# Differential attention: the accumulator is copied to SBUF before the two maps are subtracted

**Profile.** One profiled execution on the slowest core, in us unless ns is written; L12 is line 12 of the kernel. 1 busy time (PEld: TensorE's weight loads), 2 busy tenths in 40 slices (PEclk: granted clock), 3 DMA queues, 4 the chain that ended last, 5 costly groups with the idle time before them and its releaser, 6 DMA issues.

```text
span 2182.1 us, 38057 instructions; the slowest of 8 cores (2154.9 to 2182.1 us)
## 1 busy us (share of the span) xinstructions
PE 1894.9 (87%) x14835; PEld 1160.8 (53%) x15016; DVE 776.7 (36%) x1522; ACT 482.0 (22%) x764; POOL 192.2 (9%) x242
## 2 busy tenths in 40 slices
PE   1468589889889889688879999999999999999995
PEld 1334267567567567467745544545454454545442
DVE  2733322432432442422341243241523414143348
ACT  2722233444444443400230000000000000000004
POOL 0010110221221110010000000000000000000000
PEclk9998799999999999789979999999999999999998
DMA  6764563663663661889045435434452544345204
GB/s 162 236 60 41 50 82 47 73 70 47 73 69 49 71 74 32 205 121 131 1 78 78 59 58 78 78 55 62 78 75 48 73 78 71 47 78 78 39 1 174
DMA packets 278198, 167.77 MB, mean 77 GB/s; under 512 B 137905, under 2 KB 266929, under 8 KB 273144
## 3 DMA queue, kind: packets, MB, share of 16 engines
q0 software_dynamic: 248368, 114.06, 42.1%
q1 hardware_dynamic: 29656, 51.26, 7.6%
HBM read 257.89 MB, written 21.45 MB: 128 GB/s over the span
## 4 chain that ended last, share of the span: by engine, by line
PE 78%; DVE 9%; issue 5%; DMA 4%; ACT 2%; DVEq 1%; another core or an unknown queue 0%; SPq 0%; ACTq 0%; POOLq 0%
PE score L692 16%; PE score L695 16%; PE bank L711 14%; PE bank L511 7%; PE bank L594 3%; PE bank L662 3%; PE score L662 2%; PE bank L485 2%; PE bank L495 2%; DMA xs<-xin 2%; PE score L557 2%; PE score L426 2%; PE bank L426 2%; PE bank L621 2%; DVE hres L1193 1%
## 5 line engine op out<-in xcount | busy, mean ns | idle before, releaser
L692 PE MATMUL score<-n2T,wgu 128*128 128x512 bf16 (+1 forms) x2078 | 363.7, 326 | 5.0 <-issue 1.9
L695 PE MATMUL score<-n2T,wgu 128*128 128x512 bf16 (+1 forms) x2068 | 362.3, 325 | 2.3
L711 PE MATMUL bank<-wd,actT 128*128 128x512 bf16 x1551 | 342.5, 379 | 12.8 <-DVE hres L1193 7.3
L1193 DVE TENSOR_TENSOR hres<-bank,hres 128x512 f32<-128x512 f32 x396 | 271.3, 691 | 69.8 <-PE bank L711 69.0
L1169 DVE TENSOR_TENSOR actT<-score,sgt 128x512 bf16<-128x512 f32 x132 | 73.7, 558 | 622.0 <-ACT sgt L887 622.0
L692 PEld LDWEIGHTS score<-n2T,wgu 128*128 128x128 bf16 x2112 | 178.8, 98 | 176.3 <-issue 5.5
L695 PEld LDWEIGHTS score<-n2T,wgu 128*128 128x128 bf16 x2112 | 178.8, 98 | 166.2
L887 ACT ACTIVATE sgt<-score 128x512 f32<-128x512 f32 x132 | 64.7, 490 | 903.1 <-PE score L695 903.1
L711 PEld LDWEIGHTS bank<-wd,actT 128*128 128x128 bf16 x1584 | 153.8, 98 | 198.4 <-issue 14.9
L833 ACT ACTIVATE pt<-score,cols 128x1024 bf16<-128x1024 f32 x128 | 141.6, 1113 | 211.2 <-PE score L557 104.0
L511 PEld LDWEIGHTS bank<-w,xO 128*128 128x128 bf16 x2048 | 118.3, 98 | 13.2 <-issue 3.5
(11 more groups left out here) (222 smaller groups left out, 1767.0 us busy)
## 6 DMA issues: line engine op xcount, KB each, us to landing
wgu<-w_gate POOLq DMA_DIRECT2D x22, 1024.0 KB, 9.5
wgu<-w_up POOLq DMA_DIRECT2D x22, 1024.0 KB, 13.6
wd<-w_down POOLq DMA_DIRECT2D x11, 2048.0 KB, 12.8
xs<-xin SPq DMA_DIRECT2D x17, 1024.0 KB, 9.0
w<-w_in POOLq DMA_DIRECT2D x32, 512.0 KB, 7.9
y<-hres SPq DMA_DIRECT2D x9, 1024.0 KB, 3.9
ktm<-ck POOLq DMA_DIRECT2D x16, 512.0 KB, 6.8
vc<-cv POOLq DMA_DIRECT2D x16, 512.0 KB, 10.9
```

What stands on the lines that cost most here:

```text
L692: mm = pe.matmul(bkf(bA)[:, 0:n], lhsT=wgu[pair % 2][:, c, 0, sub * 128:(sub + 1) * 128], rhs=n2T[:, c, c0:c0 + n], start=(c == 0), stop=( ...
L695: mm = pe.matmul(bkf(bB)[:, 0:n], lhsT=wgu[pair % 2][:, c, 1, sub * 128:(sub + 1) * 128], rhs=n2T[:, c, c0:c0 + n], start=(c == 0), stop=( ...
L711: mm = pe.matmul(bkf(b), lhsT=actT[g % 2][:, i, tt * 128:(tt + 1) * 128], rhs=wd[g % 2][:, i, cb * 512:(cb + 1) * 512], start=(i == 0), st ...
L1193: dve.tensor_tensor(out=hv, in0=bkf(b), in1=hv, op=ALU.add).then_inc(free[b], 1)
```

**Starting point.**

| what | value |
|---|---|
| time, median of 3 runs | 2181.66 us |
| profiled execution, its own time | 2183.14 us |
| its span, slowest core | 2182.1 us |
| TensorE busy, whole span | 1894.9 us (87%) |
| VectorE busy, whole span | 776.7 us (36%) |
| stretch of the attention, 305 to 945 us: TensorE busy | 551.04 us of 640 |
| same stretch: VectorE busy | 234.28 us |
| same stretch: ScalarE busy | 268.81 us |
| same stretch: granted TensorE clock | 0.95 |

**Computes.**

```python
logits = (jnp.einsum('bqhmd,bkhmd->bhmqk', q, k2).astype(jnp.float32) * ATT_SCALE
          + bias[None, :, None].astype(jnp.float32))
logits = jnp.where(mask, logits, NEG_INF)
a = jax.nn.softmax(logits, axis=-1)
wts = a[:, :, 0] - lam * a[:, :, 1]
o = jnp.einsum('bhqk,bkhe->bqhe', wts.astype(v.dtype), v)
o = _rmsnorm(o, g_subln, SUBLN_EPS) * (1.0 - lambda_init)
```

**Modification.**

`difference` runs once for each tile of each head, 72 times. It now first copies the 258 columns of the accumulator from PSUM to a new SBUF tile, osb, and counts s_ow on that copy. Reciprocal, weight and sum read osb; the multiplication and the addition are one instruction, scalar_tensor_tensor. There is one osb for all tiles. A buffer of another stage, stateT, gets a fixed address to make room.

```diff
     wbuf = sb("wdiff", [128, 9, 128], F32)
+    osb = sb("osb", [128, 258], F32)
...
-    stateT = sb("stateT", [128, 2, 8, 16], F32)
+    stateT = sb("stateT", [128, 2, 8, 16], F32, 38 * K)
...
         def difference(h, t):
 
             b, nf = use[("O", h, t)]
-            o, s_ = bkf(b), sm[:, h % 2, :, :]
+            o, s_ = osb, sm[:, h % 2, :, :]
             dve.wait_ge(full[b], nf)
+            dve.tensor_copy(out=o[:, :], in_=bkf(b)[:, 0:258]).then_inc(s_ow, 1)
+            dve.wait_ge(s_ow, 9 * h + t + 1)
             dv = rc[:, h % 2, t, :]
             mark(dve.reciprocal(out=dv, in_=o[:, 0:258].rearrange("p (m c) -> p m c", c=129)[:, :, 128]))
             mark(dve.scalar_tensor_tensor(out=cw[:, t:t + 1], in0=o[:, 128:129], scalar=cols[:, C_NEGLAM:C_NEGLAM + 1], in1=dv[:, 1:2], op0=ALU.mult, op1=ALU.mult))
             if h:
                 dve.wait_ge(s_ob, h)
-            mark(dve.tensor_scalar(out=wbuf[:, t, :], in0=o[:, 129:257], scalar1=cw[:, t:t + 1], scalar2=None, op0=ALU.mult))
-            dve.tensor_tensor(out=wbuf[:, t, :], in0=o[:, 0:128], in1=wbuf[:, t, :], op=ALU.add).then_inc(s_ow, 1)
-            dve.wait_ge(s_ow, 9 * h + t + 1)
+            mark(dve.scalar_tensor_tensor(out=wbuf[:, t, :], in0=o[:, 129:257], scalar=cw[:, t:t + 1], in1=o[:, 0:128], op0=ALU.mult, op1=ALU.add))
             dve.scalar_tensor_tensor(out=sqj[:], in0=wbuf[:, t, :], scalar=dv[:, 0:1], in1=wbuf[:, t, :], op0=ALU.mult, op1=ALU.mult, accum_out=s_[:, 0, t:t + 1]).then_inc(s_ssq, 1)
             dve.wait_ge(s_ssq, 9 * h + t + 1)
```

**Outcome.** Run time went down by 0.65%.

| what | before | after |
|---|---|---|
| time, runs compared (three before, two after) | 2178.46 to 2182.77 us | 2167.66 and 2168.11 us |
| ratio, with its 95% interval | | 0.9935 [0.9911, 0.9959] |
| span of the profiled execution, slowest core | 2182.1 us | 2167.1 us |
| mean of the 8 cores' spans | 2168.4 us | 2157.4 us |
| attention of core 4, first to last reciprocal | 612.8 us | 600.8 us |

The account below looks back on a forecast made before the run. TensorE was taken to set the attention's pace, waiting mostly for VectorE to release the second accumulator. 14 us gained less 1 us lost gave 13 us off 2181.66 us: 2168 us, range 2154 to 2182 us.

Parts of the forecast that it names:

- Total and direction: Whole kernel: faster by 13 us, 0.6% of 2181.66 us, to 2168 us; chance of within 2% put at 0.97.
- The costs of the instructions: VectorE, each tile: about 0.85 us removed; copy 0.42 us, sum 0.35 us and gaps add 0.97 us, 0.12 us more.
- What the waits give: TensorE's attention waits for both accumulators: 24 waits, each 0.87 us shorter, 21 us, counted at two thirds, 14 us.
- What the longer queue costs: VectorE works 9 us longer, nearly all in idle time; 1 us lost at the late copies ending a head.
- The strongest way to the other side: Freed waits return before the next scores or head's end; VectorE's 9 us of added work show in full: 2190 us.

**Why the prediction was right, and where its terms were not.**

**The cause of the measured gain is the earlier release of the second accumulator.** With every instruction of the change kept, and only the release moved from the copy back to the weighted sum, the kernel took 1.0044 [1.0015, 1.0073] of the time before, against 0.9935 with the change. TensorE's wait for the accumulators was 41.4 us in the one and 13.3 us in the other, and the attention of core 4 took 626.0 and 600.8 us.

**Total and direction: right.** 2168 us was predicted; 2167.66 and 2168.11 us were measured, against 2178.46 to 2182.77 us before. So exact a hit is luck in part: the gain was sized 8 us too small and the loss 8 us too small, and the two errors cancel.

**The costs of the instructions: right.** 0.42 us was put down for the copy, and it took 0.427 us. The fused sum was put at 0.35 us and took 0.352 us. A tile was to take 0.12 us longer, and takes 2.18 us in place of 2.05 us. The second accumulator was to be free 0.87 us sooner; it is free after 2.61 us in place of 3.46 us, 0.85 us sooner. The copy was taken from an addition over 256 columns that the profile of the kernel before showed. The Trainium skill, "VectorE: DVE Perf Modes", in its section on the TRN2 errata, has for a float32 addition of N columns the formula (N + 151)/0.96 ns; for 258 columns that gives an estimate of 426 ns, and the copy's row shows 427 ns, though it is a copy and not an addition.

**What the waits give: mis-sized.** 24 waits of 0.87 us were counted at two thirds, 14 us, for the reason that some are shorter than 0.87 us. Only one of them was (0.44 us, on core 2 of the kernel before); the other 23 had lasted 0.91 us or longer. They gave all of it: 35.2 us became 13.3 us, so 22 us.

**What the longer queue costs: mis-sized.** 1 us was put down for it, at the late copies at the end of a head, on the ground that nearly all of VectorE's added work falls into its idle time. That row did grow by only 0.6 us (15.9 to 16.5 us). But two other rows of waits took back about 9 us: that for the copy of k rose from 0.2 to 6.4 us, that for the exponentials behind the bias addition from 2.5 to 4.9 us. The bias addition and the copy of k stand behind the pair in VectorE's one queue. At the copy of k, which the projections wait for, the queue ends 0.27 us later, and TensorE arrives 0.85 us sooner, so that the two miss each other by 1.1 us more than before, in 6 places. The wait for the exponentials grows mostly by the longer queue alone: it was 4.2 us, and that for the copy of k 0.2 us, when only the release was moved back behind the sum. With the sum of squares left out for the second tile of each pair and for tile 8, which shortens the queue behind the release and leaves the release alone, these two rows fell from 11.3 to 6.1 us, and the attention of core 4 went from 600.8 to 596.1 us.

**The strongest way to the other side: its mechanism is there, its size isn't.** It said that the freed waits would come back in front of the next scores or at the end of a head, behind the same VectorE queue, with 2190 us. They do come back, by about 40% (9 of 22 us), though mostly in front of the next projection. Where VectorE's queue is lengthened further, they come back in full: with the same copy, but a multiplication and an addition in place of the fused sum, the kernel took 1.0049 [1.0033, 1.0065], slower than before by some 11 us: the wait for the accumulators was 21.2 us, 13.5 us less than before, and the three rows behind the queue 19 us more. So the change needs both its parts, the copy for the release and the fused sum to pay for the copy. Whether a fused sum would gain without any copy wasn't tried.

**Reading SBUF in place of PSUM is not the gain.** The multiplication took 350 ns from PSUM, and from the copy 318 ns on average and 286 ns in the median, the reciprocal 170 and 166 ns, and the copy itself costs 427 ns. The Trainium skill says in "VectorE: DVE Perf Modes", section "Rules for kernel authors", that work on a matmul's output may copy PSUM to SBUF first if many operations follow. By these rows 30 to 64 ns for an instruction of 128 columns would not pay for 427 ns; the copy pays here by what it releases. For chained operations the same section advises to minimize their number, but also not to try to fuse for performance. The runs agree with the first and not with the second: one fused sum of 0.352 us in place of 0.318 + 0.10 + 0.292 = 0.71 us, with the gap between the two, is the difference between 0.9935 and 1.0049.

**Where the time lies.** The attention of core 4, from the first to the last reciprocal, went from 612.8 to 600.8 us, and TensorE's waits in it from 75.6 to 62.0 us. Of the slowest core of each profiled execution, 2182.1 and 2167.1 us, the attention fell by 18.7 us, from 619.5 to 600.8 us. The waits in it fell by 15.1 us. The prediction had no term for TensorE's clock, and that is most of the rest: at a granted clock of 0.96 before and 0.97 after, the lower clock took an estimated 22 and 16 us, from the clock and TensorE's busy time in stretches of 2 us. Against it, the slowest core's attention began 4.7 us later after than before, for a reason that the runs don't show. As a mean over the eight cores the attention fell by 14.4 us and the span by 11.0 us.

**What to carry to other kernels.**

When an engine's wait is for a PSUM bank, look for the instruction that releases the bank, and ask how far up the queue it could stand. A copy that adds work to an engine that is one third busy can pay by releasing early. Then read what stands behind it in the same queue, and who waits for that: an engine that is set free sooner meets the same queue sooner, and here it paid back 9 of 22 us. When both accumulators of a pair were copied before anything else, with a second buffer and no more instructions, the kernel took 0.9878 [0.9841, 0.9915] of the time before, and the attention of core 4 595.0 us in place of 600.8 us; so where two are waited for together, copy both first.

**What the hardware showed besides.**

In these traces TensorE's granted clock fell after some of its longer waits, and this made such a wait cost more than its length. Stretches of 2 us of the kernel before, core 2, around the end of a head (columns: stretch, its length, busy time and instructions of TensorE, its weight loads, VectorE, ScalarE, GpSimd, then the granted clock, the DMA share and GB/s):

```profile
466.00:468.00 2.00, 0.55 (x10) 0.38 (x7) 1.65 (x6) 0.50 (x1) 2.00 (x4) 1.00 0.89 58
468.00:470.00 2.00, 0.43 (x3) 0.27 (x4) 1.66 (x6) 2.00 (x5) 0.52 (x2) 1.00 0.98 75
470.00:472.00 2.00, 2.00 (x9) 0.75 (x8) 1.35 (x6) 0.29 (x2) 1.84 (x3) 0.73 1.50 135
472.00:474.00 2.00, 2.00 (x12) 1.31 (x11) 1.27 (x5) 0.00 (x0) 0.00 (x0) 0.50 1.83 181
474.00:476.00 2.00, 2.00 (x11) 0.81 (x10) 0.00 (x0) 1.27 (x3) 0.00 (x0) 0.92 1.82 181
476.00:478.00 2.00, 1.95 (x15) 1.07 (x14) 1.29 (x5) 1.96 (x3) 0.00 (x0) 1.00 1.82 181
```

TensorE was busy for 0.98 of 4 us, from 466 to 470 us. Then, already at work again, it was granted 0.73, 0.50 (1.2 GHz) and 0.92 of its clock, and was back at the full 2.4 GHz at 476 us. The busy DMA alone isn't the reason: it is as busy in the last stretch, at the full clock.

Not every gap does this. At one place of the first head cores 2 and 4 of that execution waited alike, 2.63 and 2.64 us, with the DMA at 0 GB/s; the projection behind it then took 3.54 us on core 2 and 1.89 us on core 4. The two lines are from TensorE's timelines of core 2, 341 to 353 us, and of core 4, 338 to 350 us:

```profile
348.10 3.54 PE L495 MATMUL bank<-xF,w 128*128 128x512 bf16 x8
...
345.02 1.89 PE L495 MATMUL bank<-xF,w 128*128 128x512 bf16 x8
```

With like waits, 74.9 to 77.1 us in sum, four cores of that execution came through the attention at 0.97 and four at 0.96, and 5.5 to 6.8 us apart. Where the waits grew, the clock was lower and the length grew by more than the waits did: with the release moved back behind the sum the waits were 7.8 us longer, and the attention 13.2 us longer at 0.96; with the sum in two instructions they were 5.8 us longer, and it was 17.1 us longer at 0.95. The estimate of what the lower clock took gives the difference within 3 us: 17 us before, 20 and 26 us in these two. On the cores of the kernel before it was 22 us on core 2 and 17 us on core 4. Why the clock falls on one core and not on another at the same place stays open, and no run changed the clock by itself.
